# Block-recursive triangular inverses: the transposed inverse made by TensorE transposes and a ScalarE copy instead of a third product and a second VectorE subtraction

## What was changed

For the steps of the middle levels (n from 4 to 23) the second of the two products, px times xt, is dropped, and with it VectorE's subtraction into `xt`. In its place TensorE transposes the four new matrices `xi` into the same PSUM bank (`flip`), and ScalarE copies them from there into `xt`. In TensorE's turn n the transposes of step n-2 stand between the right product of step n and the product of step n-1; ScalarE's copy of step n-2 stands at the end of its own turn n. The first level and the last one compute what they did. The one counter of updates is split into several, so that each wait names what it needs.

```diff
--- before.py
+++ after.py
@@ -1020,17 +1020,13 @@
         px = k.proj[:, K0:K0 + 8].rearrange("p b (j t) -> p (b j) t", j=2).rearrange("p (g e) t -> p g e t", g=4)
         with k.stage(f"delta_inverse{l}") as st:
             block = st.block
-            masked, right, copied, both, updated = st.signals(5)
+            masked, right, copied, both, inverse_in, turned_first, flipped, turned_in, turned_last = st.signals(9)
             sb.begin(st.signals(14))
             N = 28
             LAST = N - 4
 
             def bank(b):
                 return k.ps[:, b, :].rearrange("p (e t) -> p e t", e=4)
-
-            def updates(n):
-
-                return 2 * n + 2 if n < LAST else 2 * LAST + n - LAST + 1
 
             @block.gpsimd
             def _(pool):
@@ -1041,7 +1037,7 @@
                 def mask(n):
                     if n >= 4:
                         dve.wait_ge(right, n - 4 + 1)
-                        dve.wait_ge(updated, updates(n - 4))
+                        dve.wait_ge(turned_first, min(n - 4, 3) + 1)
                     dve.tensor_tensor(mt[:, n % 4], lower[:, n % 4], row_bc(level[:, n // 4], 4), ALU.mult).then_inc(masked, 1)
                 for n in range(4):
                     mask(n)
@@ -1051,15 +1047,17 @@
                     b = 2 + 2 * (g % 2)
                     if n < 4:
                         dve.wait_ge(right, n + 1)
-                        dve.tensor_tensor(xi[:, g], ident, bank(g % 2), ALU.subtract).then_inc(updated, 1)
+                        dve.tensor_tensor(xi[:, g], ident, bank(g % 2), ALU.subtract).then_inc(inverse_in, 1)
                         dve.wait_ge(masked, n + 1)
-                        dve.tensor_tensor(xt[:, g], ident, mt[:, g], ALU.subtract).then_inc(updated, 1)
+                        dve.tensor_tensor(xt[:, g], ident, mt[:, g], ALU.subtract).then_inc(turned_first, 1)
                     else:
                         dve.wait_ge(both, n - 4 + 1)
-                        dve.wait_ge(updated, updates(n - 4))
+                        dve.wait_ge(inverse_in, n - 4 + 1)
                         if n < LAST:
-                            dve.tensor_tensor(xi[:, g], xi[:, g], bank(b), ALU.subtract).then_inc(updated, 1)
-                        dve.tensor_tensor(xt[:, g], xt[:, g], bank(b + 1), ALU.subtract).then_inc(updated, 1)
+                            dve.tensor_tensor(xi[:, g], xi[:, g], bank(b), ALU.subtract).then_inc(inverse_in, 1)
+                        else:
+                            dve.wait_ge(turned_in, n - 8 + 1)
+                            dve.tensor_tensor(xt[:, g], xt[:, g], bank(b + 1), ALU.subtract).then_inc(turned_last, 1)
                     if n + 4 < N:
                         mask(n + 4)
                     sb.vector(dve, n)
@@ -1070,11 +1068,11 @@
                     g = n % 4
                     pe.wait_ge(masked, n + 1)
                     if n >= 4:
-                        pe.wait_ge(updated, updates(n - 4))
+                        pe.wait_ge(inverse_in, n - 4 + 1)
                     if n >= 6:
                         pe.wait_ge(copied, n - 6 + 1)
                     elif n >= 2:
-                        pe.wait_ge(updated, updates(n - 2))
+                        pe.wait_ge(inverse_in, n - 2 + 1)
                     for e in range(4):
                         mm = pe.matmul(bank(g % 2)[:, e], mt[:, g, e], xi[:, g, e] if n >= 4 else k.ident, start=True, stop=True)
                     mm.then_inc(right, 1)
@@ -1082,19 +1080,39 @@
                 def both_products(n):
                     g = n % 4
                     pe.wait_ge(copied, n - 4 + 1)
-                    if n >= 6:
-                        pe.wait_ge(updated, updates(n - 2))
+                    if n < 8:
+                        pe.wait_ge(turned_first, n - 4 + 1)
+                    else:
+                        pe.wait_ge(turned_in, n - 8 + 1)
                     b = 2 + 2 * (g % 2)
                     if n < LAST:
+                        if n >= 6:
+                            pe.wait_ge(inverse_in, n - 2 + 1)
                         for e in range(4):
-                            pe.matmul(bank(b)[:, e], xt[:, g, e], px[:, g, e], start=True, stop=True)
+                            mm = pe.matmul(bank(b)[:, e], xt[:, g, e], px[:, g, e], start=True, stop=True)
+                    else:
+                        if n < LAST + 2:
+                            pe.wait_ge(turned_in, n - 6 + 1)
+                        else:
+                            pe.wait_ge(turned_last, n - 2 - LAST + 1)
+                        for e in range(4):
+                            mm = pe.matmul(bank(b + 1)[:, e], px[:, g, e], xt[:, g, e], start=True, stop=True)
+                    mm.then_inc(both, 1)
+
+                def flip(n):
+                    g = n % 4
+                    pe.wait_ge(inverse_in, n + 1)
+                    if n >= 6:
+                        pe.wait_ge(turned_in, n - 6 + 1)
                     for e in range(4):
-                        mm = pe.matmul(bank(b + 1)[:, e], px[:, g, e], xt[:, g, e], start=True, stop=True)
-                    mm.then_inc(both, 1)
+                        mm = pe.transpose(bank(3 + 2 * (g % 2))[:, e], xi[:, g, e], k.ident)
+                    mm.then_inc(flipped, 1)
                 sb.turn(pe)
                 for n in range(N + 1):
                     if n < N:
                         right_product(n)
+                    if 4 <= n - 2 < LAST:
+                        flip(n - 2)
                     if n >= 5:
                         both_products(n - 1)
                     sb.tensor(pe, n)
@@ -1109,6 +1127,10 @@
                             act.wait_ge(both, n - 8 + 1)
                         act.activation(px[:, n % 4], bank(n % 2), ACT.Copy).then_inc(copied, 1)
                     sb.scalar(act, n)
+                    m = n - 2
+                    if 4 <= m < LAST:
+                        act.wait_ge(flipped, m - 4 + 1)
+                        act.activation(xt[:, m % 4], bank(3 + 2 * (m % 2)), ACT.Copy).then_inc(turned_in, 1)
                 sb.scalar(act, N)
 
 
```

## The program it belongs to

```python
def gated_delta_rule(q, k, v, g, beta):
    ...
    decay = jnp.exp(jnp.where(lower, g[..., :, None] - g[..., None, :], -jnp.inf))
    kk = jnp.einsum('bnhcd,bnhed->bnhce', k, k)
    lmat = jnp.where(strict, beta[..., :, None] * kk * decay, 0.0)
    amat = lmat + jnp.eye(DN_CHUNK, dtype=lmat.dtype)
    rhs = jnp.concatenate([v * beta[..., None], k * (beta * jnp.exp(g))[..., None]], axis=-1)
    sol = lax.linalg.triangular_solve(amat, rhs, left_side=True, lower=True, unit_diagonal=True)
    ...
```

## The kernel as it stood

| what | before |
|---|---|
| median of 3 runs | 3657.05 us (3655.64 to 3659.56) |
| span of the profiled execution | 3652.1 us |
| TensorE (PE) busy over the span | 3423.3 us, 94% |
| TensorE weight loads (PEld) | 3045.8 us, 83% |
| VectorE (DVE) busy | 2542.7 us, 70% |
| ScalarE (ACT) busy | 1895.9 us, 52% |
| the inverse stage of layer 0, about | 278 to 361 us of the span |
| the inverse stage of layer 1, about | 968 to 1057 us of the span |

### One profiled run, no edit

How to read it: one execution, slowest core, us unless ns; L and a number is a source line. 1 busy time by engine, 2 the same in 40 slices (tenths; PEclk the granted TensorE clock), 3 DMA queues, 4 the chain that set the end, 5 groups by cost and what they waited for, 6 DMA issues and landing times. The chain is left out here.

```text
span 3652.1 us, 54737 instructions
## 1 busy us (share of the span) xinstructions
PE 3423.3 (94%) x21795; PEld 3045.8 (83%) x21795; DVE 2542.7 (70%) x3082; ACT 1895.9 (52%) x2068; POOL 108.6 (3%) x63
## 2 busy tenths in 40 slices
PE   5999999999997899999999998997788999999999
PEld 5989889999787688888888887995688999968887
DVE  7867565487665588888888886634754887595665
ACT  3544444263543577667766764533433445564554
POOL 1000000010000010011011100000000000000000
PEclk9999999999997899999999998998999999999999
DMA  7730356368013499999999994541043555405554
GB/s 264 273 115 1 116 220 246 143 205 294 6 70 116 174 365 361 360 360 364 362 360 359 364 339 173 185 162 53 8 155 118 182 184 178 145 1 169 193 195 156
DMA packets 291526, 739.15 MB, mean 202 GB/s; under 512 B 12817, under 2 KB 12818, under 8 KB 285586
## 3 DMA queue, kind: packets, MB, share of 16 engines
q1 hardware_dynamic: 291346, 736.69, 56.9%
HBM read 735.59 MB, written 1.05 MB: 202 GB/s over the span
## 5 line engine op out<-in xcount | busy, mean ns | idle before, releaser
L2143 DVE TENSOR_TENSOR weight_ring_low<-weight_ring,weights_high 128x2048 fp32r<-128x2048 f32 x224 | 508.1, 2310 | 103.2 <-ACT weights_high L2080 103.1
L2080 ACT ACTIVATE weights_high<-weight_ring 128x2048 fp32r<-128x2048 f32 x224 | 415.7, 1908 | 1.9 <-DMA weight_ring<-in_moe_w 1.9
L2008 PE MATMUL psum_all<-weight_ring_low,expert_in_turn_high 128*128 128x512 f32 x896 | 352.6, 394 | 0.0
L3281 PE MATMUL psum_all<-peer_h_high,expert_rows_high 128*128 128x256 f32 x1024 | 291.0, 284 | 5.0 <-DVE expert_rows_low L3329 5.0
L3281 PE MATMUL psum_all<-peer_h_low,expert_rows_high 128*128 128x256 f32 x1024 | 290.7, 284 | 0.0
L3281 PE MATMUL psum_all<-peer_h_high,expert_rows_low 128*128 128x256 f32 x1024 | 290.6, 284 | 0.0
L460 PE MATMUL psum_all<-h_high_projections,high_projections 128*128 128x256 f32 x960 | 273.8, 285 | 11.3 <-DVE h_low_projections L326 8.9
L460 PE MATMUL psum_all<-h_low_projections,high_projections 128*128 128x256 f32 x960 | 271.0, 282 | 0.0
L460 PE MATMUL psum_all<-h_high_projections,weight_ring_low 128*128 128x256 f32 x960 | 270.0, 281 | 0.0
L2143 DVE TENSOR_TENSOR weight_ring_low<-weight_ring,first_weights_high 128x2048 fp32r<-128x2048 f32 x112 | 257.7, 2342 | 2.4 <-issue 2.4
L3303 ACT ACTIVATE expert_rows_high<-expert_rows 128x1024 fp32r<-128x1024 f32 x128 | 135.3, 1058 | 193.0 <-PE psum_all L3281 190.9
(11 more groups left out here) (655 smaller groups left out, 9440.9 us busy)
## 6 DMA issues: line engine op xcount, KB each, us to landing
weight_ring<-in_moe_w SPq DMA_DIRECT2D x336, 1024.0 KB, 5.1
weight_ring<-in_w_in SPq DMA_DIRECT2D x48, 2048.0 KB, 8.6
expert_rows<-in_peer_down SPq DMA_DIRECT2D x128, 512.0 KB, 3.3
expert_rows<-in_peer_up SPq DMA_DIRECT2D x128, 512.0 KB, 3.2
weight_ring<-in_ffn_halves SPq DMA_DIRECT2D x42, 1024.0 KB, 6.0
branch_out<-in_ada_w SPq DMA_DIRECT2D x64, 512.0 KB, 9.9
weight_ring<-in_w_out SPq DMA_DIRECT2D x6, 2048.0 KB, 8.6
weight_ring<-in_ada_w SPq DMA_DIRECT2D x4, 2048.0 KB, 13.8
```

What stands on the lines that cost most here:

```text
L2008: mm = pe.matmul(k.ps[:, q, :], x[:, c], w[:, c], start=(c == 0 and n == 0), stop=(c == KC - 1 and n == 2))
L2080: act.activation(high[q][:, h * HALF:(h + 1) * HALF], k.ring[:, q, h * HALF:(h + 1) * HALF], ACT.Copy).then_inc(high_made[q], 1)
L2143: dve.tensor_tensor(k.low[:, q, part], k.ring[:, q, part], high[q][:, part].bitcast(F32), ALU.subtract).then_inc(low_made[q], 1)
L3281: mm = pe.matmul(half(k.ps, 2 * (s % 3)), w, x[:, c], start=(c == 0 and q == 0), stop=(c == KC - 1 and q == 2))
```

## Measured

Change in run time: -0.5%.

The changed kernel takes 3638.66 us (3636.58 to 3640.88) against 3657.05 us, a ratio of 0.995 with a 95% interval of 0.9937 to 0.9962: 18.4 us less.

The account below looks back on a forecast made before the run. TensorE was taken to bound the inverse stage; 17.6 us saved there minus 2 us of stalls gave about 16 us off, so 3641 us, with a range from 3635 to 3648 us.

Parts of the forecast that it names:

- TensorE bounds the inverse stage: Middle of layer 1's inverse stage: TensorE busy 10.00 of 10.00 us, VectorE 6.31, ScalarE 2.60, so TensorE's work per step counts.
- 0.44 us a step on TensorE, 17.6 us in 40 steps: Inverse stage: dropped product 0.89 us, four transposes about 0.45 us; 20 steps in each of 2 layers save 17.6 us.
- VectorE's subtraction was not on the path: Inverse stage steps: VectorE loses 0.68 us of work a step, claimed not to be on the path.
- Stalls of about 1 us a layer, 2 us in all: Transposes wait for their bank around step 8, and for the fresh subtraction in steps without attention products; 2 us subtracted.
- The way to the other side: Subtraction-transpose-copy dependence, ScalarE in order, stalls TensorE 0.6 us in each of 40 steps; about 3664 us; slower given 0.02.

## Review

### Why the prediction was right, and which term of it was mis-sized

**TensorE bounds the inverse stage: right, and it is the main cause.** Both inverse stages together became 17.5 us shorter in the profiles, of 18.4 us that the kernel gained (3657.05 to 3638.66 us). When the transposes were made full fp32 products with the identity again, and nothing else was touched, the stages went back from 80.0 and 81.2 us to 88.9 and 88.7 us; before the change they were 89.3 and 89.4 us. When every transpose was made twice, they went to 88.4 and 88.1 us. So the gain in the stages follows TensorE's instructions, in both directions. That the stages' 17.5 us come so near to the 17.6 us of the sum is partly luck: the steps gave 18.2 us, and the waits and the clock, told below, moved that up and down by up to 1.3 us.

**0.44 us a step on TensorE, 17.6 us in 40 steps: right.** The prediction took 0.89 us for four products from the timeline, and 0.45 us for four transposes from eight transposes of another stage. In the changed kernel the four hold TensorE for 0.44 us, and two steps take 6.32 us in place of 7.23 us, 0.455 us a step. The Trainium skill, Perfetto Trace Analysis, section Transposes, asks to write a logical transpose as a transpose and not as a matmul; the trace agrees, with 80.0 against 88.9 us for the first layer's stage.

**VectorE's subtraction was not on the path: right but for one place in each layer.** Taking 13.6 us a layer (20 x 0.68) off VectorE, with TensorE's time put back by the products with the identity, left the stages 0.4 and 0.7 us shorter. Giving VectorE the copy in ScalarE's place, so that it had its old number of instructions, left the whole gain standing (3637.17 us against 3658.37 us of the kernel before beside it). The prediction's reason was the middle of the stage, where VectorE has time to spare. In the steps with attention it is almost full, and there TensorE did wait for it once a layer: 0.6 us before the change, not at all after it, and 0.8 us with the copy on VectorE.

**Stalls of about 1 us a layer, 2 us in all: mis-sized.** The prediction subtracted 2 us for new waits of TensorE, for the transposes' bank near step 8 and for fresh subtractions in the steps without attention. The first stall was where the prediction had it; the second did not come, as this is the only wait for another engine that TensorE's weight loads show inside the stage, in either layer. In the changed kernel the transposes of one step near step 8 wait for their place in PSUM, which ScalarE frees behind the table load and three logarithms. ScalarE and TensorE in the timeline of layer 1:

```profile
981.34 1.28 ACT L1375 ACT_TABLE_LOAD   x1
...
982.64 1.35 ACT L1375 ACTIVATE weight_ring<-weight_ring 128x384 f32<-128x384 f32 x3
...
983.89 0.57 ACT L1133 ACTIVATE invT<-psum_all 128x512 f32<-128x512 f32 x1
...
984.58 0.42 PEld L1108 LDWEIGHTS psum_all<-tables,hidden_in 128*128 128x128 f32 x4 [0.61 <-DVE hidden_in L1057]
984.61 0.63 PE L1108 MATMUL psum_all<-tables,hidden_in 128*128 128x128 f32 x4 [0.45 <-ACT invT L1133]
```

The copy (L1133) begins at 983.89, ends at 984.46, and the transposes' loads begin at 984.58 after 0.61 us of idle time. The row of the loads names the subtraction L1057 as the releaser, but that had ended at 984.00, so the copy was the last to come, as the row of the matmuls has it; moving the copy ahead of the logarithms took the idle time from 0.8 to 0.2 us a layer. Yet the kernel before had a wait of its own in the same turn, for VectorE, and it is gone. Its group of lines in layer 1's stage:

```profile
L1294 PEld LDWEIGHTS psum_all<-weight_ring,tables 128*128 128x128 f32 x16 | 2.4, 191 | 0.6 <-DVE weight_ring L1329 0.6
```

The old wait went because VectorE lost work, and not because the new one covers it: with the copy put on VectorE it was back, at 0.8 us, and with ScalarE's copy moved ahead, so that the new wait was gone, only 0.1 us of it showed. The stage of layer 0 as a whole, before and then after (its length, then TensorE's busy time):

```profile
278.40:367.70 89.30, 87.69 (x696) 82.61 (x697) 66.26 (x112) 37.34 (x72) 0.00 (x0) 0.98 0.00 1
```

```profile
278.20:358.20 80.00, 78.52 (x616) 73.46 (x617) 52.83 (x92) 46.92 (x92) 0.00 (x0) 0.98 0.00 1
```

TensorE was idle for 1.6 us of the stage before and for 1.5 us after; in layer 1 it was 1.6 and 1.4 us. So the waits cost nothing on balance where the prediction subtracted 1 us a layer: it counted the new wait, above its measured size, and did not set against it the wait that VectorE's relief takes away. These 2 us are most of the way from 3641 us, as predicted, to 3638.66 us, beside the clock below and stages that no edit touches, which move the total by as much.

**The way to the other side**, a stall of 0.6 us in most steps, did not happen: in the middle of the changed kernel's stage TensorE is busy 10.00 of 10.00 us. That subtraction and copy have a product and a piece of attention to hide behind fits this and was not tested by itself.

**What the prediction did not have: the clock.** TensorE idles ahead of the stage (in layer 1 before the change it is busy for 0.05 of the 2 us from 966 to 968), and its granted clock falls to half, 1.2 of 2.4 GHz. Layer 1, windows of 1 us; first before, from the fourth us of the stage, and then after, from the fifth:

```profile
971.00:972.00 1.00, 1.00 (x4) 0.82 (x4) 0.98 (x2) 0.00 (x0) 0.00 (x0) 0.50 0.00 0
972.00:973.00 1.00, 1.00 (x11) 1.00 (x10) 0.90 (x2) 0.72 (x2) 0.00 (x0) 0.99 0.00 0
```

```profile
963.00:964.00 1.00, 1.00 (x6) 0.91 (x6) 0.90 (x3) 0.22 (x1) 0.00 (x0) 0.50 0.00 0
964.00:965.00 1.00, 1.00 (x7) 1.00 (x7) 0.59 (x1) 0.94 (x3) 0.00 (x0) 0.58 0.00 0
```

Before, half speed lasted from about 968.6 to 972.0 us of the span, after from the stage's first transposes at 958.8 to about 964.8, 2.6 us longer, which costs some 1.3 us of work at full speed. In layer 0 half speed lasted 3.4 us in both profiles. That is why layer 1 gained 8.2 us in these profiles and layer 0 9.3 us.

**What stays open.** With TensorE's old time put back, by products with the identity or by doubled transposes, the kernel took 3650.05 and 3651.78 us, 8.3 and 5.2 us under the kernel before, of which the stages explain 1.1 and 2.2 us. For the products with the identity the interval of the ratio (0.9969 to 0.999) leaves at least 2.6 us unexplained; for the doubled transposes it holds what the stages explain (0.9976 to 0.9995). Of the eight times with the products six lie from 3648.39 to 3651.07 us and two at 3655.64 and 3657.70 us, near the kernel before. The kernel before timed against itself gave 1.0003 (0.9993 to 1.0012). The rest lies in stages that the edits don't touch, and two profiles of the same program show such stages to move by up to 1.3 us, one of them with the granted clock. What ties it to these kernels was not found. The lengths of the inverse stages don't depend on it.

### What to carry to other kernels

Where TensorE is the limit and a matrix and its transpose are both kept, compute one and transpose it: in fp32 a transpose of 128x128 cost 0.11 us and a product 0.22 us, and the copy out can go to whichever engine has time. An engine with time to spare in the mean of a stage can still hold the limit up in one step (VectorE, busy for 66 of 89 us, did so for 0.6 us), so price a new wait net of the waits that the same change takes away. For an edit worth half a per cent, measure the stage's own ends in the trace; stages that the edit doesn't touch can move the total by some us.

### What the runs showed of the hardware that I had not expected

An fp32 product with the identity costs TensorE twice a transpose of the same matrix: 8.9 us more in a stage of 80 transposes, 0.11 us each. And an inverse stage, which follows a pause of TensorE, runs at half clock near its start for a time that differs from one profile to the next, 3.4 and 6.0 us in layer 1 of the two shown here, a difference worth 1.3 us.
